# Forming the last branch's gated sum in PSUM, with four output column groups stepped along

## The diff under test

The last branch's `y` tiles go to two `main` and two `turn` banks in turn. VectorE writes the gated product back into the tile's own bank, adds `merged` there, and takes the low part from there; ScalarE takes the high part from there too. The four full-width output tiles get banks of their own (three `work` banks and `pv`). From `y` tile 4 on, each `y` tile is followed by one step `k` of all four output tiles, and the last four steps come after the last `y` tile.

```diff
@@ -117,7 +117,6 @@
 
 
 LAST_DVE = 5
-AHEAD = 3
 KEPT0 = dict(post_mix=0, post_ffn=len(OUT_TILES))
 N_KEPT = len(OUT_TILES) + len(DOWN_TILES)
 SUMMED = [("post_mix", m) for m in range(len(OUT_TILES)) if m not in (KD - 1, len(OUT_TILES) - 1)] + [("post_ffn", m) for m in range(KD - 1)]
@@ -359,6 +358,12 @@
         pv = psum("pv")
         ffn_bank = [work[:2], main]
         x_bank = [work[2], pv]
+        out_bank = work + [pv] + 4 * main
+
+        def y_bank(b, d):
+
+            return turn[d % 2] if b == BR[-1] and d % 4 > 1 else main[MAIN_AT[("y", b, d)] % 2]
+
         lat_bank = [work[2], pv, work[0], work[1]]
 
         t5_loaded = sem("t5_loaded")
@@ -898,7 +903,37 @@
                 wait_split(l, ("C", 2))
                 for j in range(2):
                     head_pair(l, "C", j)
-                branch_out(l, "C")
+                def project(k):
+
+                    wait_split(l, ("merged", k))
+                    for m in range(4):
+                        n = PIECE[f"out{m // 2}"]
+                        if k == 0:
+                            wait_piece(l, n)
+                        a = 256 * k + P * (m % 2)
+                        mm = three(out_bank[m][:, :], w_hi[:, n % SLOTS, a:a + P], w_lo[:, n % SLOTS, a:a + P],
+                                   h_hi[:, k, :], h_lo[:, k, :], k == 0, k == KD - 1)
+                        if k == KD - 1:
+                            mm.then_inc(main_done, 1)
+
+                n = PIECE["branchC"]
+                wait_piece(l, n)
+                for d in range(KD):
+                    if d < 2:
+                        wait_main(l, MAIN_AT[("y", "C", d)])
+                    elif d >= 4:
+                        wait_split(l, ("merged", d - 4))
+                    for k in range(2):
+                        if d == 0:
+                            wait_split(l, ("o", "C", k))
+                        a = DM * k + P * d
+                        mm = three(y_bank("C", d)[:, :], w_hi[:, n % SLOTS, a:a + P], w_lo[:, n % SLOTS, a:a + P],
+                                   o_hi[:, k, :], o_lo[:, k, :], k == 0, k == 1)
+                    mm.then_inc(main_done, 1)
+                    if d >= 4:
+                        project(d - 4)
+                for k in range(4, KD):
+                    project(k)
 
 
                 def out_tile(m, ks=range(KD)):
@@ -907,22 +942,17 @@
                     n = PIECE[f"out{d // 2}"]
                     if ks[0] == 0:
                         wait_piece(l, n)
-                        if m < 2:
-
-                            pe.wait_ge(y_used, at(l, 4 * KD, 3 * KD + 6 + m + 1))
-                        else:
+                        if m >= 6:
 
                             pe.wait_ge(kept_done, l * N_KEPT + m - 1)
                     for k in ks:
-                        if m == 0:
-                            wait_split(l, ("merged", k))
                         a = 256 * k + P * (d % 2)
-                        mm = three(main[m % 2][:, cols], w_hi[:, n % SLOTS, a:a + P], w_lo[:, n % SLOTS, a:a + P],
+                        mm = three(out_bank[m][:, cols], w_hi[:, n % SLOTS, a:a + P], w_lo[:, n % SLOTS, a:a + P],
                                    h_hi[:, k, cols], h_lo[:, k, cols], k == 0, k == KD - 1)
                     if ks[-1] == KD - 1:
                         mm.then_inc(main_done, 1)
 
-                for m in range(KD):
+                for m in range(4, KD):
                     out_tile(m)
                 out_tile(KD, range(3))
                 mean_square(l, "post_mix", 0)
@@ -1036,7 +1066,7 @@
 
                 sc, kept = scratch_of[name], kept_of[name]
                 d, cols = (OUT_TILES if name == "post_mix" else DOWN_TILES)[m]
-                bank = (main if name == "post_mix" else work)[m % 2]
+                bank = out_bank[m] if name == "post_mix" else work[m % 2]
                 act.wait_ge(main_done, at(l, N_MAIN, (WOUT0 if name == "post_mix" else DOWNM0) + m + 2))
                 if m >= 2:
 
@@ -1258,7 +1288,7 @@
                     head_pair(l, "C", j)
                 for d in range(KD):
                     act.wait_ge(merged_done, at(l, 3 * KD, 2 * KD + d + 1))
-                    hi(l, ("merged", d), h_hi[:, d, :], merged[:, d, :], 0.5)
+                    hi(l, ("merged", d), h_hi[:, d, :], y_bank("C", d)[:, :], 0.5)
 
                 for m in range(KD + 2):
                     keep(l, "post_mix", m)
@@ -1613,25 +1643,26 @@
             def gate_outputs(l, b):
 
                 def merged_lo(d):
-                    lo(l, ("merged", d), h_lo[:, d, :], merged[:, d, :], h_hi[:, d, :], 0.5)
+                    lo(l, ("merged", d), h_lo[:, d, :], y_bank(b, d)[:, :], h_hi[:, d, :], 0.5)
 
                 for d in range(KD):
-                    m = MAIN_AT[("y", b, d)]
+                    m, bank = MAIN_AT[("y", b, d)], y_bank(b, d)[:, :]
                     dve.wait_ge(main_done, at(l, N_MAIN, m + 2))
                     dve.wait_ge(tanh_done, at(l, 4 * KD, KD * BR.index(b) + d + 1))
-                    dst = merged[:, d, :] if b == BR[0] else yt[:, d % 2, :]
-                    if b != BR[0] and d >= 2:
+                    dst = merged[:, d, :] if b == BR[0] else bank if b == BR[-1] else yt[:, d % 2, :]
+                    if b not in (BR[0], BR[-1]) and d >= 2:
 
                         dve.wait_ge(merged_done, at(l, 3 * KD, KD * (BR.index(b) - 1) + d - 1))
-                    dve.scalar_tensor_tensor(out=dst, in0=gates_of[b][:, d, :], scalar=1.0, in1=main[m % 2][:, :],
+                    dve.scalar_tensor_tensor(out=dst, in0=gates_of[b][:, d, :], scalar=1.0, in1=bank,
                                              op0=ALU.add, op1=ALU.mult).then_inc(y_used, 1)
                     if b != BR[0]:
                         dve.wait_ge(y_used, at(l, 4 * KD, KD * BR.index(b) + d + 1))
-                        dve.tensor_tensor(merged[:, d, :], merged[:, d, :], yt[:, d % 2, :], ALU.add).then_inc(merged_done, 1)
-                    if b == BR[-1] and d >= KD - AHEAD:
-                        merged_lo(d - (KD - AHEAD))
-                for d in range(AHEAD, KD) if b == BR[-1] else ():
-                    merged_lo(d)
+                        total = bank if b == BR[-1] else merged[:, d, :]
+                        dve.tensor_tensor(total, merged[:, d, :], dst, ALU.add).then_inc(merged_done, 1)
+                    if b == BR[-1] and d:
+                        merged_lo(d - 1)
+                if b == BR[-1]:
+                    merged_lo(KD - 1)
 
             for l in range(0, L):
                 steps[0] = 0
```

## The program it belongs to

```python
y = jnp.einsum('bsnc,ncd->bsnd', branches, w_branch)
gates = jax.nn.sigmoid(gate_logits...).reshape(b, s, N_BRANCH, D_MODEL)
merged = jnp.sum(gates * y, axis=2)
m = merged @ w_out
...
x = x + rms_norm(m, ln_post_mix[l])
h = rms_norm(x, ln_pre_ffn[l])
```

## Where the time went without the edit

| | before |
|---|---|
| median of 3 runs | 1838.32 us (1836.74 to 1844.27) |
| profiled execution | 1841.33 us, span 1839.5 us |
| mean granted TensorE clock | 0.979 |
| TensorE matmul busy | 1733.3 us (94%) |
| VectorE busy | 919.1 us (50%) |
| ScalarE busy | 437.6 us (24%) |
| GpSimd busy | 1113.8 us (61%) |

### Profiler output for the unedited kernel

One profiled execution on the slowest core, in us unless ns is written; L12 is line 12 of the kernel. 1 busy time (PEld: TensorE's weight loads), 2 busy tenths in 40 slices (PEclk: granted clock), 3 DMA queues, 4 the chain that ended last, 5 costly groups with the idle time before them and its releaser, 6 DMA issues. The chain is left out here.

```text
span 1839.5 us, 22435 instructions
## 1 busy us (share of the span) xinstructions
PE 1733.3 (94%) x8678; PEld 1432.0 (78%) x8678; DVE 919.1 (50%) x1740; ACT 437.6 (24%) x1007; POOL 1113.8 (61%) x1223
## 2 busy tenths in 40 slices
PE   6899999889899999999979999997998999999997
PEld 5778778667688888888867786885776988888886
DVE  4654663886646444410165537548756564444002
ACT  3441322323232111100144413122232421111000
POOL 8545556344647777767684364654354697777674
PEclk9999999999999999999999999999999999999998
DMA  4212222111121222222231132221111122222222
GB/s 182 86 46 99 62 73 89 48 68 49 66 93 69 92 92 100 99 79 95 100 131 46 46 107 78 87 74 46 63 53 69 70 92 92 107 99 77 95 95 77
DMA packets 27465, 151.43 MB, mean 82 GB/s; under 512 B 3611, under 2 KB 6939, under 8 KB 13504
## 3 DMA queue, kind: packets, MB, share of 16 engines
q1 hardware_dynamic: 23600, 141.22, 21.5%
q10 hardware_dynamic: 3760, 8.78, 1.5%
HBM read 147.88 MB, written 4.70 MB: 83 GB/s over the span
## 5 line engine op out<-in xcount | busy, mean ns | idle before, releaser
L510 POOL TENSOR_SCALAR w_hi<-raw 128x512 fp32r<-128x512 f32 (+3 forms) x576 | 375.6, 661 | 685.6 <-DMA raw<-stream 685.6
L514 POOL TENSOR_TENSOR w_lo<-raw,w_hi 128x512 fp32r<-128x512 f32 (+3 forms) x576 | 714.0, 1250 | 0.0
L555 PE MATMUL main<-h_hi,w_hi 128*128 128x512 f32 (+1 forms) x576 | 208.0, 361 | 10.8 <-DVE h_lo L1315 7.4
L658 PE MATMUL main<-h_hi,w_lo 128*128 128x512 f32 x512 | 210.2, 411 | 0.0
L658 PE MATMUL main<-h_hi,w_hi 128*128 128x512 f32 x512 | 208.8, 408 | 1.2 <-DVE gates L1334 1.1
L658 PE MATMUL main<-h_lo,w_hi 128*128 128x512 f32 x512 | 207.9, 406 | 0.0
L556 PE MATMUL main<-h_lo,w_hi 128*128 128x512 f32 (+1 forms) x576 | 205.6, 357 | 0.0
L557 PE MATMUL main<-h_hi,w_lo 128*128 128x512 f32 (+1 forms) x576 | 205.4, 357 | 0.0
L555 PE MATMUL work<-h_hi,w_hi 128*128 128x512 f32 (+1 forms) x512 | 194.8, 381 | 3.6 <-DVE h_lo L1315 2.7
L556 PE MATMUL work<-h_lo,w_hi 128*128 128x512 f32 (+1 forms) x512 | 193.4, 378 | 0.0
L557 PE MATMUL work<-h_hi,w_lo 128*128 128x512 f32 (+1 forms) x512 | 193.3, 378 | 0.0
(11 more groups left out here) (246 smaller groups left out, 3122.8 us busy)
## 6 DMA issues: line engine op xcount, KB each, us to landing
raw<-stream SPq DMA_DIRECT2D x106, 1024.0 KB, 4.8
raw<-stream SPq DMA_DIRECT2D x32, 704.0 KB, 4.0
raw<-stream SPq DMA_DIRECT2D x4, 832.0 KB, 4.5
x<-x_in ACTq DMA_DIRECT2D x4, 512.0 KB, 11.4
t_line<-t_first ACTq DMA_DIRECT2D x2, 1024.0 KB
rpb<-rpb_line ACTq DMA_DIRECT2D x32, 64.0 KB, 3.0
out<-x SPq DMA_DIRECT2D x16, 128.0 KB, 1.8
bias_b<-t_line ACTq DMA_DIRECT2D x2, 768.0 KB, 4.5
```

Of the source, the lines that this page charges most:

```text
L510: pool.tensor_scalar(w_hi[:, slot, parts[q]], raw[:, slot, parts[q]], 1.0, 0.0, ALU.mult, ALU.add).then_inc(piece_hi, 1)
L514: e = pool.tensor_tensor(w_lo[:, slot, part], raw[:, slot, part], w_hi[:, slot, part].bitcast(F32), ALU.subtract)
L555: pe.matmul(dst, a_hi, b_hi, start=first, stop=False, **kw)
L658: mm = pe.matmul(main[m % 2][:, :], w, (h_lo if which == 1 else h_hi)[:, k, :], start=(s % STEPS == 0), stop=(s % STEPS == STEPS - 1))
```

## Measured

The edit cost 0.66% of the run time.

The changed kernel takes 1852.24 us (median of 7 runs, 1849.95 to 1855.03), against 1838.32 us before (7 runs, 1836.74 to 1845.17). The ratio is 1.0066, with a 95% interval of 1.0049 to 1.0084: slower by 13.9 us. The profiled execution of after took 1850.96 us (span 1849.1 us, mean granted clock 0.975).

The account below looks back on a forecast made before the run. TensorE was taken to set the pace. The fourth piece's first user 3.8 us later, plus 1.7 counted for a second slow stretch, made 5.5 us per layer, 11 us in two layers: 1849 us, slower, range 1840 to 1857 us.

Parts of the forecast that it names:

- 9.9 us per layer are removable: Last branch and first four column groups: without waits 144 matmuls need 32.7 us instead of 42.59, 9.9 us less per layer.
- VectorE would compete less with GpSimd: During GpSimd's split of the second weight piece: VectorE's operands in PSUM, less competition, split expected at 492 instead of 494.08.
- A stop of about 5 us for the second weight piece: After 36 matmuls, at 487.1, TensorE needs the second piece, expected split at 492, and stops for about 5 us.
- 3.4 us for one slow-clock stretch behind it: Among the remaining 108 matmuls, one stretch at 1.2 instead of 2.4 GHz, kept as before, costs 3.4 us.
- The fourth piece takes 12.6 us from issue to split: Issued at about 518.5 instead of 510.87, ready at 531.1; its first user starts 3.8 us later, TensorE idling some 5.
- Up to 3.4 us for a second slow stretch, 1.7 counted: Around the wait for the fourth piece: a second slow-clock stretch may cost up to 3.4 us; 1.7 to 2 counted.
- 5.5 us per layer, 11 in all: Net loss forecast from the late fourth piece and second slow-clock stretch: 5.5 us per layer, 11 us in two layers.
- The way to the other side: Clock stays high, later norm's slack absorbs the late piece: some 5 us gained per layer, 1829 us; faster by over 0.5%: 0.06.

## Looking back

### Why the prediction was right

The kernel was predicted at 1849 us, slower, with a range of 1840 to 1857 us, and took 1852.24 us against 1838.32 before (ratio 1.0066, 1.0049 to 1.0084).

The main cause: stepping four column groups together ties up two weight pieces for the whole stage. TensorE stops twice per layer for a piece that GpSimd has not yet split, 4.0 us for the second and 5.4 us for the fourth, and loses more to a lower clock behind each stop. From the branch's first `y` matmul to the end of output tile 7 the change takes 57.49 us, where the kernel before takes 54.10 and a kernel that steps only two groups, so that one piece alone is tied up, takes 44.15. So the stops cost 57.49 - 44.15 = 13.3 us per layer, more than the 54.10 - 44.15 = 10 us that the rest of the change wins. They share it about evenly: with the late piece's wait alone taken away (its tiles use the third piece's weights) the ratio to the kernel before falls from 1.0066 to 0.9971, with the early piece's alone (two steps use the first piece's weights) to 0.9979. With neither in the way, two groups stepped took 0.9892 and the sum in PSUM without any steps 0.9910.

Point by point:

- *9.9 us per layer are removable, the stage needing 32.7 us for its 144 full-width matmuls.* Right: with two groups stepped, the same 144 matmuls took 32.64 us at full clock, 9.95 us less than before. That VectorE would compete less with GpSimd was right too: its operations beside GpSimd went from up to 1.75 us to 0.69 us, what the same addition took before while GpSimd stood still, and the split of the second piece went from 9.9 to 7.3 us (484.68 to 492.00). The Trainium skill says so on the page "SBUF — State Buffer", section "Who interferes with whom": a VectorE instruction with two SBUF inputs contends with a GpSimd instruction that reads SBUF, one with at most one SBUF input, outside the two-port modes, does not. This trace agrees, with these numbers.
- *A stop of about 5 us for the second weight piece, which TensorE needs after 36 matmuls and GpSimd has split at 492.* It was ready at 492.0; the stop was 4.0 us, mostly since the stage began 0.75 us later than before.
- *3.4 us for one slow-clock stretch behind it.* Too much: this term was taken over from the kernel before, where the clock was low from 495.02 to 501.73. Here the granted clock was 0.50 (1.2 GHz) and the matmuls 0.43 us apart from 492.63 to 496.03 only, which lost about 1.7 us. With the shorter stop, the four groups took 4.0 us less than before and not 1.7.
- *The fourth piece takes 12.6 us from issue to split, is issued when the first is given back, and makes its first user wait some 5 us.* Right: 529.56 - 517.13 = 12.4 us, and a wait of 5.4 us.
- *Up to 3.4 us for a second slow stretch, 1.7 counted.* About right: of the 18.90 - 11.51 = 7.4 us that tiles 4 to 7 lost, 5.6 us are the gap between matmuls at the stop, and 1.8 us the slow clock behind it.
- *5.5 us per layer, 11 in all.* The stage lost 3.4 us in the first layer and 3.2 in the second. The term that was mis-sized is the first slow stretch, 3.4 us for 1.7. In the profiled executions a loss that was not in the sum took its place: the stretch behind the stage in the second layer, the rest of the projection and the norm, took 54.93 us at a mean clock of 0.94 against 52.17 at 1.00 before, 2.8 us. The first layer has the slow clock there in both kernels. That the change brought this loss about is not shown: with only two groups stepped, where TensorE does not stop in the stage, the same stretch took 54.92 us in the first layer and 53.77 in the second, at 0.94 and 0.97.
- *The way to the other side: slack in the norm absorbs the late piece.* It did not: with that piece's wait taken away the kernel took 0.9971 of the time before instead of 1.0066.

So the mechanism and both waits were as argued, while the total came closer than its terms, and that is in part luck: the two stages lost 6.6 us of the 11 forecast. The two profiled executions differ by only 9.6 us in span: these 6.6, the 2.8 in the second norm, and 0.2 elsewhere. The one of before was 3.0 us above its median and the one of after 1.3 us below, which makes up the 13.9 us of the medians. Which stretches account for those 4.3 us between executions is open; the mean clock of the seven runs of after ranged from 0.974 to 0.977.

### What to carry to other kernels

Before several output groups are accumulated side by side, ask of each weight buffer when it is first needed and when it is given back: one group after another needs the pieces one by one, side by side needs them all at the first step and frees them all at the last, and the loads and splits behind them move by as much. Stepping only the groups that share one piece kept all of the gain here, 1.1% faster instead of 0.7% slower. Where VectorE works beside a GpSimd that splits weights, leaving one of its inputs in PSUM is worth a trial: here that went with 0.69 us instead of up to 1.75 us for an operation, and a kernel 0.9% faster.

### What the runs showed of the hardware that was not expected

The clock's price did not follow the length of the stop. Before, stops of 1.7, 1.8 and 1.3 us within 8 us of each other went with a mean clock of 0.92 in a stage of 42.59 us; after, one stop of 4.0 us went with 0.96 in 38.59 us. Of the slow clock around the 5.4 us stop a part passed while TensorE stood still anyway: the granted clock was already 0.50 from 528.00 to the end of the stop at 529.62, and full rate was back 4.0 us later, at 533.61.

Nor did the same waits in the same code always bring the slow clock. The norm behind the stage, which the change does not touch, has TensorE wait some 0.6 and then 1.7 us in each layer of every kernel. Its stretch, first with the sum in PSUM but no steps, then with two groups stepped, both without a stop of over 0.3 us in the stage ahead:

```profile
525.11:577.24 52.13, 48.14 (x362) 45.43 (x361) 34.39 (x91) 23.37 (x61) 34.82 (x40) 1.00 0.23 82
1421.46:1475.17 53.71, 49.65 (x362) 46.95 (x361) 34.47 (x91) 23.35 (x61) 34.92 (x40) 0.97 0.22 79
```

```profile
524.48:579.40 54.92, 50.81 (x362) 48.10 (x361) 34.49 (x91) 23.36 (x61) 34.65 (x40) 0.94 0.22 77
1424.26:1478.03 53.77, 49.62 (x362) 46.92 (x361) 34.52 (x91) 23.37 (x61) 34.67 (x40) 0.97 0.22 79
```

So this stretch differs by up to 2.8 us from layer to layer and from kernel to kernel. What decides it is open, and a difference of that size in one execution is not to be put down to a change.
